# Threshold steps of a top-k search: from GpSimd to ScalarE, behind each count

## The chip, the cores and the metric

The kernel runs on one core of a Trainium2 chip. The metric is the device time of one execution in microseconds (us). The kernel before was timed in three runs; one more execution was profiled.

## The reference

The program is one step of a one-layer decoder. A prompt of 1024 tokens and 64 sample tokens go through an input projection, a state-space group and an attention group, an output projection and a mixture of 64 experts. What matters here is the attention group: an indexer scores all keys for each query, and attention runs over the best 256 of the causal ones only.

```python
dots = jnp.einsum('bthd,bsd->bths', qi, ki).astype(jnp.float32) * IDX_DIM ** -0.5
sc = jnp.einsum('bths,bth->bts', jax.nn.relu(dots), wi.astype(jnp.float32)) * N_IDX_HEADS ** -0.5
sc = jnp.where((key_pos[None, :] <= tpos[:, None])[None], sc, -jnp.inf)
_, idx = lax.top_k(sc, n_sel)                     # n_sel = 256
```

## The kernel before

The prompt's queries form 8 tiles of 128 rows; tile i has (i + 1) x 128 keys. Tiles 0 and 1 have at most 256 keys and need no search. The others are searched for a threshold, the 256th largest score of each row: each score becomes a 32-bit integer that sorts like the score, split into a high and a low half of 16 bits, and a binary search of 16 + 16 steps finds the threshold's bits. Each step counts the keys of a row that reach a candidate and moves the candidate up or down.

The index stage is `index_phase`, from about 408 to 579 us. It has one block of code for each engine; the engines run their blocks side by side, each in the order written, and wait for one another on semaphores. Every stage ends with a barrier of all engines, and the next one, `prompt_attention_phase`, starts behind it. In the second part of the index stage, from about 463 us, three things go on:

- VectorE searches tiles 2, 3 and 4 (`EARLY`), with counts and steps of its own (`KeySearch.bit`, line 1562 and following). It prepares the keys of tiles 5 and 6 (`SIGNED`), narrows them to the low halves after step 16 (`SignSearch.narrow`, lines 1662 to 1673, called behind its own step 20), and marks the chosen keys of all five tiles (`mark`, lines 1595 to 1621). Before it marks tile 5 it waits for that tile's last step (`last_bit`, line 1679). It ends the stage with four copies out of PSUM and one addition (lines 1422, 1424).
- ScalarE counts for tiles 5 and 6 by signs. `sign_count` (line 1699) is one activation over all keys of a tile: the sign of (key - candidate), with the row's sum taken by the accumulator. The candidate, negated, is in `nb`, which has two columns that are used in turn. The profile shows each count as an ACTIVATE, which writes to a buffer nobody reads (`eh` for tile 5 with 768 keys, `sel` for tile 6 with 896), and a read of the accumulator of 128x1.
- GpSimd takes the steps. `sign_step` has two operations of 128x1: line 1708 compares the sum with `least` and gives the step's size or zero, and line 1711 writes the next `nb`. The following count of that tile waits for it on the semaphore `stepped`.

The counts of both tiles alternate (`sign_order`): tile 5 step 0, tile 6 step 0, tile 5 step 1, and so on, 64 in all. They are dealt out to eight batches of eight. In each batch ScalarE first copies two banks of transposed keys of one of the eight sample sequences out of PSUM (line 1323), then does its eight counts. TensorE transposes the keys of one bank (line 1474) once the bank before was copied. After each fourth batch ScalarE and TensorE do the scores of four sample sequences in turns (lines 1490, 1336, 1498). GpSimd also fetches the keys of the sample sequences with indirect DMAs (line 1242), those of sequence b + 3 behind the eight steps of batch b.

A third search by signs, that of the sample's 64 rows, runs in `prompt_attention_phase` with the same `sign_count` and `sign_step`. ScalarE's table of functions is loaded when a function is needed that the present one lacks.

Of the kernel before, what the change touches and what calls it, by code (L numbers as in the profile page):

```python
# [22 lines left out]
ACT = mybir.ActivationFunctionType  # L23
# [22 lines left out]
TOPK = 256  # L46
# [30 lines left out]
def new_sem(nc, name):  # L77
    HELD.append(nc.alloc_semaphore(name))
    return HELD[-1]
# [1080 lines left out]
def index_phase(nc, cst, psum, a, t, x):  # L1160

    TURN, SETS = 4, NB // 4
    with ExitStack() as ctx:
# [33 lines left out]
        sd_ps, sr_made, ws_ps = sem("sd_ps"), sem("sr_made"), sem("ws_ps")  # L1197
        bias01 = sem("bias01")
        signed = {i: sign_buffers(nc, ctx, f"signed{i}", P) for i in SIGNED}
        chain = Chain(sem("index_chain"))  # L1200

# [6 lines left out]
        sign_order = [(i, b) for half in range(2) for b in range(16 * half, 16 * half + 16) for i in SIGNED]  # L1208
        per_batch = len(sign_order) // NB
        block = ctx.enter_context(nc.Block())  # L1210

        @block.sync
        def _(sp):
            for r in range(8):
                sp.dma_start(pt[r:P:8], a["page_table"].rearrange("b j -> j b"),
                             allow_slow_non_contiguous=True).then_inc(pt_land, 16)
            for h in range(IH):
                for half in range(2):
                    sp.dma_start(qib[64 * half:64 * half + 64, h],
                                 t["qiT"][64 * (h % 2):64 * (h % 2) + 64, h // 2, SEQ:TOK]).then_inc(qib_land, 16)  # L1220

        @block.gpsimd
        def _(pool):
# [17 lines left out]
            def gather_keys(b):  # L1241
                nc.gpsimd.indirect_dma_start(
                    out=kx[:, b % KR].rearrange("p k d -> p (k d)"), out_offset=None,
                    in_=a["cache_kidx"][0].rearrange("n (r k) d -> (n r) (k d)", r=8),
                    in_offset=bass.IndirectOffsetOnAxis(ap=gidx[:, b:b + 1], axis=0)).then_inc(kx_land[b % KR], 16)
# [42 lines left out]
                nc.gpsimd.affine_select(out=diag, in_=diag, pattern=[[-1, P]], compare_op=ALU.is_ge,  # L1288
                                        fill=NEG, base=0, channel_multiplier=1).then_inc(bias01, 1)
            for b in range(NB):  # L1290
                for i, at in sign_order[b * per_batch:(b + 1) * per_batch]:
                    sign_step(nc, pool, signed[i], at)
                if b + KR < NB:
                    pool.wait_ge(kxT_ps, 2 * b + 2)
                    gather_keys(b + KR)
# [4 lines left out]
        @block.scalar  # L1300
        def _(act):
            for n, (i, c0, c1) in enumerate(chunks):
                for m in range(2):
                    g = 2 * n + m
                    act.wait_ge(d_ps, g + 1)
                    if 1 <= n <= first:
                        act.wait_ge(r_used, 2 * g - 2)
                    elif n > first:
                        act.wait_ge(acc_ps, g - 2 * first - 1)
                    nc.scalar.activation(relu[:, 2 * m:2 * m + 2, 0:c1 - c0], psum[:, 2 * m:2 * m + 2, 0:c1 - c0],  # L1310
                                         ACT.Relu).then_inc(r_made, 1)

            def signs(batch):
                for i, b in sign_order[batch * per_batch:(batch + 1) * per_batch]:
                    _, _, at, wide, _ = signed_tile(x, i)
                    sign_count(nc, act, signed[i], x["find"]["lo" if b >= 16 else "hi"][:, at:at + wide],
                               x["find"]["eh" if i == SIGNED[0] else "sel"][:, KEYS - wide:], b)

            def read_keys(b, q):
                act.wait_ge(kxT_ps, 2 * b + q + 1)  # L1320
                if b >= TURN:
                    act.wait_ge(sd_ps, 5 * (b // TURN))
                nc.scalar.copy(kxT[:, b % TURN, 4 * q:4 * q + 4],  # L1323
                               psum[:, 7, :].rearrange("p (j k) -> p j k", j=4)).then_inc(kxT_read, 1)

            for s in range(SETS):
                for l in range(TURN):
                    for q in range(2):
                        read_keys(TURN * s + l, q)
                    signs(TURN * s + l)  # L1330
                for k, c in enumerate(order):
                    n, w = 5 * s + k, 512 if c < 4 else NT
                    act.wait_ge(sd_ps, n + 1)
                    if n >= 2:
                        act.wait_ge(ws_ps, n - 1)
                    nc.scalar.activation(rs[:, n % 2, 0:w], psum[:, 5 + n % 2, 0:w], ACT.Relu).then_inc(sr_made, 1)
# [176 lines left out]
class KeySearch:  # L1513
# [11 lines left out]
    def seq(self, ins):  # L1525
        self.dve.wait_ge(self.chain.sem, self.chain.did(ins))
# [104 lines left out]
class SignSearch(KeySearch):  # L1631
# [11 lines left out]
    def opened(self):  # L1643

        nc, k = self.nc, self.k
        rows, _, _, n, _ = self.regions[0]
        self.halved(0)
        nc.vector.memset(k["least"][0:rows], 2.0 * TOPK - 1.0 - n)
        nc.vector.memset(k["nb"][0:rows, 0:1], 0.5 - 32768.0).then_inc(self.keys_ready, 1)

    def narrow(self):
# [13 lines left out]
    def narrowed(self):  # L1665

        nc, k, seq = self.nc, self.k, self.seq
        rows, _, first, n, _ = self.regions[0]
        h, th, cnt, want = (k["hi"][0:rows, first:first + n], k["thr"][0:rows], k["cnt"][0:rows], k["want"][0:rows])
        seq(nc.vector.tensor_scalar(k["sel"][0:rows, 0:n], h, th, 0.0, ALU.is_gt, ALU.add, accum_out=cnt))  # L1670
        seq(nc.vector.tensor_scalar(want, cnt, -1.0, float(TOPK), ALU.mult, ALU.add))
        seq(nc.vector.tensor_scalar(k["least"][0:rows], want, 2.0, -1.0 - n, ALU.mult, ALU.add))
        nc.vector.memset(k["nb"][0:rows, 0:1], 0.5 - 32768.0).then_inc(self.keys_ready, 1)

    def last_bit(self):
# [10 lines left out]
def sign_buffers(nc, ctx, name, rows):  # L1686

    g = {n: ctx.enter_context(nc.sbuf_tensor(f"{name}_{n}", [rows, w], F32)) for n, w in (
        ("nb", 2), ("least", 1), ("sum", 1), ("over", 1), ("cnt", 1), ("want", 1), ("ge", 1), ("thr", 1), ("tlo", 1))}
    return g | {n: new_sem(nc, name + "_" + n) for n in ("keys_ready", "counted", "compared", "stepped")}  # L1690


def sign_count(nc, act, g, src, junk, b):

    if b % 16 == 0:
        act.wait_ge(g["keys_ready"], 1 + b // 16)
    if b:
        act.wait_ge(g["stepped"], b)
    nc.scalar.activation(junk, src, ACT.Sign, bias=g["nb"][:, b % 2:b % 2 + 1], accum_out=g["sum"][:]
                         ).then_inc(g["counted"], 1)  # L1700


def sign_step(nc, pool, g, b):

    here, there = g["nb"][:, b % 2:b % 2 + 1], g["nb"][:, 1 - b % 2:2 - b % 2]
    step = float(1 << (15 - b % 16))
    pool.wait_ge(g["counted"], b + 1)
    nc.gpsimd.tensor_scalar(g["over"][:], g["sum"][:], g["least"][:], step, ALU.is_ge, ALU.mult
                            ).then_inc(g["compared"], 1)
    pool.wait_ge(g["compared"], b + 1)  # L1710
    nc.gpsimd.tensor_scalar(there, here, g["over"][:], 0.5 * step, ALU.subtract, ALU.add).then_inc(g["stepped"], 1)


def signed_tile(x, i):

    n, at = (i + 1) * P, sum((j + 1) * P for j in EARLY + SIGNED if j < i)
    cols = slice(score_off(i), score_off(i) + n)
    return P, x["psc"][:, cols], at, n, x["pbias"][:, cols]
# [34 lines left out]
def prompt_attention_phase(nc, cst, psum, a, t, x, att):  # L1753
# [9 lines left out]
    with ExitStack() as ctx:  # L1763
# [16 lines left out]
        keys = {n: x["find"][n][0:NS, late_end:late_end + KEYS] for n in ("hi", "lo")}  # L1780
        junk_s = sb("junk_s", [NS, KEYS], BF16)
        keys |= sign_buffers(nc, ctx, "keys_s", NS)
        chain = Chain(sem("search_chain"))
        block = ctx.enter_context(nc.Block())

        @block.gpsimd
        def _(pool):
            pool.wait_ge(keys["keys_ready"], 1)
            for b in range(2):
                gather_sample(nc.gpsimd, x, a["cache_k"], x["kc"][b], x["kc_land"][b], b)  # L1790
            for b in range(32):
                sign_step(nc, pool, keys, b)
# [2086 lines left out]
```

## Time and profile before

| | |
|---|---|
| median of three runs | 2142.19 us (2141.01 to 2144.02) |
| the profiled execution | 2145.72 us |
| its span, from the first to the last instruction | 2144.0 us |
| TensorE matmuls busy | 1817.1 us, 85% of the span |
| VectorE busy | 973.6 us, 45% |
| GpSimd busy | 649.8 us, 30% |
| ScalarE busy | 566.7 us, 26% |
| the part of the index stage with the signs | from about 463 to 579.5 us |

The shares are means over stages of very different kinds. TensorE is the busiest engine of the whole, above all in the experts' stage from about 1270 us on. The index stage is read by itself: the busy time of each engine in a stretch of time, then the engines' instructions in order of time. In those rows the first number is the start in us from the beginning of the span, the second the duration in us; then come the engine, the line of the kernel, the operation and what it writes and reads. A bracket at the end of a row is idle time of the engine just before it, with what ended it. A name with a small q (SPq) is the engine's queue of instructions that issue DMAs.

### The profile page before, as it was taken

The page shows a single profiled execution, that of the slowest core. Times are in us where ns is not written, and L with a number is a line of the kernel's source. Part 1 is how long each engine was busy: PE and PEld are TensorE (multiplying, and loading weights), DVE is VectorE, ACT ScalarE, POOL GpSimd, SP SyncE. Part 2 cuts the span into 40 slices and gives each one's busy share as a digit, 9 for nine tenths or more (in the row PEclk, how much of TensorE's full clock was granted, in tenths as well). Part 3 has the DMA queues.
Part 4 walks back from the last instruction along what each step waited for, and adds up shares of the span by engine and source line. Part 5 has one row for each costly group of instructions (what it writes and reads, how often), then busy time and mean ns, then how long its engine had stood idle before and what let it go on. Part 6 is the DMA issues. An engine that isn't in the chain of part 4 may idle for free. (4 is left out here: it accounts for less than half of the span.)

```text
span 2144.0 us, 29192 instructions
## 1 busy us (share of the span) xinstructions
PE 1817.1 (85%) x8561; PEld 864.0 (40%) x8562; DVE 973.6 (45%) x1978; ACT 566.7 (26%) x1145; POOL 649.8 (30%) x1008
## 2 busy tenths in 40 slices
PE   5999978663486779778998979999999999998975
PEld 3755656421154346434444443333323333332322
DVE  4400048699799664236556642222222322222217
ACT  3000024247587843242211101111111111111105
POOL 0040000234311201001440025665655655555510
PEclk8999988585599699888999999999999999999987
DMA  7534020101020026454240369979899989999785
GB/s 283 146 137 139 2 65 6 35 10 40 1 79 1 1 115 279 160 187 166 109 153 30 116 261 345 362 244 360 245 325 377 314 302 308 359 357 340 247 288 225
DMA packets 107725, 402.98 MB, mean 188 GB/s; under 512 B 38409, under 2 KB 46397, under 8 KB 76286
## 3 DMA queue, kind: packets, MB, share of 16 engines
q1 hardware_dynamic: 77334, 298.98, 37.3%
q0 software_dynamic: 26704, 91.31, 15.0%
q10 hardware_dynamic: 3608, 11.68, 1.5%
q8 instruction: 44, 0.72, 0.1%
q14 instruction: 35, 0.29, 0.0%
HBM read 356.46 MB, written 63.95 MB: 196 GB/s over the span
## 5 line engine op out<-in xcount | busy, mean ns | idle before, releaser
L3534 PE MATMUL psum<-wx,hT_x 128*64 128x512 f32 x2208 | 516.2, 611 | 33.2 <-DMA wx<-in_w_e 27.3
L3534 PEld LDWEIGHTS psum<-wx,hT_x 128*64 128x64 f32 x2208 | 155.8, 140 | 331.2 <-issue 319.5
L3568 PE MATMUL psum<-wx,hidT_x 128*64 128x512 f32 x1104 | 248.7, 592 | 1.0 <-ACT hidT_x L3456 1.0
L2817 POOL DMA_INDIRECT hg<-scr_h,gather_idx x184 | 187.4, 1018 | 69.3 <-issue 67.4
L3488 DVE STREAM_TRANSPOSE hT_x<-hg 128x1024 f32<-128x1024 f32 x46 | 93.9, 2041 | 162.8 <-DMA hg<-scr_h,gather_idx 156.2
L3568 PEld LDWEIGHTS psum<-wx,hidT_x 128*64 128x64 f32 x1104 | 79.5, 137 | 158.0 <-issue 156.8
L3505 DVE TENSOR_SCALAR y_x<-psum,slot_gate 128x512 f32<-128x512 f32 x69 | 51.8, 751 | 175.1 <-PE psum L3568 140.3
L3441 POOL DMA_INDIRECT scr_acc<-y_x,add_idx x69 | 112.8, 1635 | 39.4 <-issue 39.4
L552 PE MATMUL psum<-hT,w 128*128 128x352 f32 (+1 forms) x384 | 121.5, 473 | 0.0
L2700 PE MATMUL psum<-wx 128*128 128x512 f32 x256 | 112.8, 600 | 1.6 <-PEq L2317 1.6
L3481 DVE TENSOR_TENSOR hid_x<-sa_x,psum 128x256 f32<-128x256 f32 x69 | 28.5, 413 | 180.7 <-ACT sa_x L3452 180.7
L3467 ACT ACTIVATE y_x<-psum,slot_gate 128x512 f32<-128x512 f32 x69 | 47.4, 687 | 223.2 <-PE psum L3568 187.7
L2817 POOL DMA_INDIRECT rows<-scr_h,gather_idx x88 | 89.7, 1019 | 32.9 <-issue 32.9
L552 PEld LDWEIGHTS psum<-hT,w 128*128 128x128 f32 x384 | 71.8, 190 | 53.8 <-issue 6.9
L3409 POOL TENSOR_TENSOR spare_x<-spare_x 128x1 f32<-128x1 f32 x138 | 25.9, 188 | 216.0 <-DVE y_x L3505 144.6
L3456 ACT COPY hidT_x<-psum 128x256 f32<-128x256 f32 x69 | 25.7, 372 | 248.3 <-PE psum L3542 248.3
L3452 ACT ACTIVATE sa_x<-psum 128x256 f32<-128x256 f32 x69 | 26.4, 383 | 233.8 <-PE psum L3534 233.8
L3488 DVE STREAM_TRANSPOSE hT_x<-rows 128x1024 f32<-128x1024 f32 x23 | 46.8, 2033 | 64.8 <-DMA rows<-scr_h,gather_idx 64.8
L2700 PEld LDWEIGHTS psum<-wx 128*128 128x128 f32 x256 | 48.8, 193 | 60.6 <-issue 60.6
L1943 PE MATMUL psum<-kT,qT 64*128 64x512 f32 (+3 forms) x192 | 52.1, 659 | 22.2 <-DVE mx L1824 15.3
L1956 PE MATMUL psum<-constants,sm 128*128 128x128 f32 x288 | 51.4, 311 | 15.4 <-ACT pT L1813 11.6
L1474 PE MATMUL psum<-constants,kx 128*128 128x128 f32 x64 | 16.3, 405 | 56.3 <-ACT kxT L1323 52.3
(726 smaller groups left out, 2921.5 us busy)
## 6 DMA issues: line engine op xcount, KB each, us to landing
wx<-in_w_e SPq DMA_DIRECT2D x201, 1024.0 KB
w_late<-in_w_ada SPq DMA_DIRECT2D x16, 1024.0 KB, 4.7
wa<-in_w_ada SPq DMA_DIRECT2D x8, 1024.0 KB, 7.9
xt<-in_x_prompt SPq DMA_DIRECT2D x16, 512.0 KB, 5.2
wx<-scr_acc SPq DMA_DIRECT2D x16, 512.0 KB, 8.3
scr_acc<-zero ACTq DMA_DIRECT2D x11, 512.0 KB, 5.4
wx<-in_w_out SPq DMA_DIRECT2D x2, 2048.0 KB, 12.1
scr_x<-x SPq DMA_DIRECT2D x8, 512.0 KB, 2.6
```

The lines of the kernel that those rows point to most:

```text
L552: mm = pe.matmul(bank[:, 0:c[1] - c[0]], lhs, hT[:, k, c[0]:c[1]], **flags)
L1943: mm = pe.matmul(score_banks(u)[:, c:c + w], t["qT"][rows, 2 * m + h % 2, i * P:(i + 1) * P], t["kT"][rows, m, c:c + w], start=True, stop= ...
L1956: mm = pe.transpose(psum[:, 4 + g % 2, (c - c0) * P:(c - c0 + 1) * P], sm[:, n % RING, c * P:(c + 1) * P], cst["ident"][:])
L2700: mm = pe.matmul(psum[:, 2 * (i % 2) + n, :], mixT[:, k, cols_of(i)], wo[:, k, n * 512:(n + 1) * 512], start=(k == 0), stop=(k == KD - 1))
L2817: pool.indirect_dma_start(out=dst[:, u * QLEN:(u + 1) * QLEN], out_offset=None, in_=scr["h2"].rearrange("r (q c) -> (r q) c", q=QUARTERS), ...
L3441: nc.gpsimd.indirect_dma_start(out=scr["acc"], out_offset=bass.IndirectOffsetOnAxis(ap=si[:, j % 2:j % 2 + 1], axis=0), in_=y[:, j % 2], i ...
L3467: nc.scalar.activation(y[:, par, 0:512], psum[:, 5, :], ACT.Copy, scale=r["slot_gate"][:, bass.ds(b, 1)]).then_inc(y_act, 1)
L3481: nc.vector.tensor_tensor(hid[:], sa[:, par], psum[:, 2 + par, FE:2 * FE], ALU.mult).then_inc(hid_made, 1)
L3488: nc.vector.transpose(hT[:, par].rearrange("p k (u i) -> p u k i", u=QUARTERS), hg[j].rearrange("p (u i k) -> p u k i", u=QUARTERS, k=KD)) ...
L3505: nc.vector.tensor_scalar(y[:, par, 512:D], psum[:, 6, :], r["slot_gate"][:, bass.ds(b, 1)], None, ALU.mult).then_inc(y_dve, 1)
L3534: mm = pe.matmul(psum[at, 2 + par, :].rearrange("p (j f) -> p j f", j=2), hT[:, par, k, at], w13[:, :, k], start=(k == 0), stop=(k == KD - 1))
L3568: mm = pe.matmul(psum[at, 5 + c, :], hidT[:, k, at], w2[:, k, c * 512:(c + 1) * 512], start=(k == 0), stop=(k == 1))
```

## The change

For tiles 5 and 6 a new function `sign_count_step` takes the place of `sign_count`, and GpSimd's calls of `sign_step` leave the index stage. ScalarE does the count as before, waits for its own sum, takes the sign of (sum + `less`) and then writes the next `nb` as an activation with the function identity, a scale of minus half the step, and the old `nb` as bias. `less` is 0.5 - `least`, so that the sign is +1 where the sum reaches `least` and -1 where it doesn't. ScalarE waits for its own operations on the semaphores `counted` and `compared`; the wait on `stepped` before a count is gone. VectorE sets `less` in `opened` and `narrowed`, which the search of the sample's rows uses too; that search keeps `sign_count` and `sign_step` on ScalarE and GpSimd.

```diff
             for b in range(NB):
-                for i, at in sign_order[b * per_batch:(b + 1) * per_batch]:
-                    sign_step(nc, pool, signed[i], at)
                 if b + KR < NB:
                     pool.wait_ge(kxT_ps, 2 * b + 2)
                     gather_keys(b + KR)
...
-                    sign_count(nc, act, signed[i], x["find"]["lo" if b >= 16 else "hi"][:, at:at + wide],
+                    sign_count_step(nc, act, signed[i], x["find"]["lo" if b >= 16 else "hi"][:, at:at + wide],
...
         nc.vector.memset(k["least"][0:rows], 2.0 * TOPK - 1.0 - n)
+        nc.vector.memset(k["less"][0:rows], 0.5 - (2.0 * TOPK - 1.0 - n))
...
         seq(nc.vector.tensor_scalar(k["least"][0:rows], want, 2.0, -1.0 - n, ALU.mult, ALU.add))
+        seq(nc.vector.tensor_scalar(k["less"][0:rows], want, -2.0, 1.5 + n, ALU.mult, ALU.add))
...
+def sign_count_step(nc, act, g, src, junk, b):
+
+    here, there = g["nb"][:, b % 2:b % 2 + 1], g["nb"][:, 1 - b % 2:2 - b % 2]
+    half = 0.5 * float(1 << (15 - b % 16))
+    if b % 16 == 0:
+        act.wait_ge(g["keys_ready"], 1 + b // 16)
+    nc.scalar.activation(junk, src, ACT.Sign, bias=here, accum_out=g["sum"][:]).then_inc(g["counted"], 1)
+    act.wait_ge(g["counted"], b + 1)
+    nc.scalar.activation(g["over"][:], g["sum"][:], ACT.Sign, bias=g["less"][:]).then_inc(g["compared"], 1)
+    act.wait_ge(g["compared"], b + 1)
+    nc.scalar.activation(there, g["over"][:], ACT.Identity, bias=here, scale=-half).then_inc(g["stepped"], 1)
```

## Rows read from the trace of the kernel before

**Rows 1.** Busy time by stretch; columns are the five engines, granted clock, DMA share, GB/s.
```profile
464.00:505.00 41.00, 9.66 (x45) 5.25 (x44) 39.81 (x142) 35.51 (x71) 22.72 (x65) 0.50 0.13 39
...
520.00:561.00 41.00, 8.03 (x40) 4.24 (x40) 33.55 (x100) 35.38 (x72) 25.52 (x64) 0.52 0.04 13
```

**Rows 2.** ScalarE in order of time, counts (columns: start, duration, engine, line, operation).
```profile
469.32 1.04 ACT L1699 ACTIVATE sel<-hi,signed_nb 128x896 bf16<-128x896 uint16 x1
470.27 0.19 ACT L1699 ACTIVATION_READ_ACCUMULATOR sel<-hi,signed_nb 128x1 f32 x1
470.36 0.92 ACT L1699 ACTIVATE eh<-hi,signed_nb 128x768 bf16<-128x768 uint16 x1
```

**Rows 3.** ScalarE in order of time, where batches begin and end.
```profile
484.40 0.56 ACT L1323 COPY kxT<-psum 128x512 f32<-128x512 f32 x1
...
495.06 0.56 ACT L1323 COPY kxT<-psum 128x512 f32<-128x512 f32 x1
...
505.21 1.06 ACT L1336 ACTIVATE rs<-psum 128x512 f32<-128x512 f32 x2
...
518.26 0.58 ACT L1323 COPY kxT<-psum 128x512 f32<-128x512 f32 x1 [2.63 <-PE psum L1474]
...
538.10 0.56 ACT L1323 COPY kxT<-psum 128x512 f32<-128x512 f32 x1
...
550.32 0.56 ACT L1323 COPY kxT<-psum 128x512 f32<-128x512 f32 x1
...
560.69 1.06 ACT L1336 ACTIVATE rs<-psum 128x512 f32<-128x512 f32 x2
```

**Rows 4.** GpSimd in order of time, steps of the threshold.
```profile
470.55 0.30 POOL L1708 TENSOR_SCALAR signed_over<-signed_sum,signed_least 128x1 f32<-128x1 f32 x1 [0.33 <-ACT sel L1699]
470.94 0.30 POOL L1711 TENSOR_SCALAR signed_nb<-signed_nb,signed_over 128x1 f32<-128x1 f32 x1
...
551.31 1.37 POOL L1708 TENSOR_SCALAR signed_over<-signed_sum,signed_least 128x1 f32<-128x1 f32 x1
```

**Rows 5.** ScalarE in order of time, in the last stage of the kernel.
```profile
2104.41 0.19 ACT L3696 ACTIVATION_READ_ACCUMULATOR wx<-wx,st 128x1 f32 x1
2104.63 0.29 ACT L3701 ACTIVATE st<-st,eps 128x1 f32<-128x1 f32 x1
2105.15 0.29 ACT L3703 ACTIVATE st<-st 128x1 f32<-128x1 f32 x1 [0.23 <-DVE st L3747]
2105.48 1.24 ACT L3705 ACTIVATE wx<-wx,st 128x1024 f32<-128x1024 f32 x1
2106.63 0.19 ACT L3694 ACTIVATE st<-st 128x1 f32<-128x1 f32 x1
```

**Rows 6.** All engines and VectorE in order of time, end of the index stage.
```profile
554.27 0.33 DVE L1621 TENSOR_SCALAR pbias<-sel 128x640 bf16<-128x640 bf16 x1
560.64 0.15 DVE L1679 TENSOR_SCALAR signed_tlo<-signed_nb 128x1 f32<-128x1 f32 x1 [6.05 <-POOL signed_nb L1711]
...
570.80 1.95 PE L1498 MATMUL psum<-rs,wm 128*32 128x512 f32 x4
...
575.70 3.57 DVE L1422 COPY ssc_key<-psum 64x512 f32<-64x512 f32 x4
```

**Rows 7.** VectorE in order of time, the narrowing of tiles 5 and 6.
```profile
505.46 0.15 DVE L1662 TENSOR_SCALAR signed_thr<-signed_nb 128x1 f32<-128x1 f32 x1
...
511.11 0.06 DVE L1673 MEMSET signed_nb<- 128x1 f32 x1
```

**Rows 8.** ScalarE in order of time, two neighbouring table loads.
```profile
19.71 1.28 ACT L214 ACT_TABLE_LOAD   x1
...
579.55 1.28 ACT L1913 ACT_TABLE_LOAD   x1 [8.43 <-PEq L1163]
```

**Rows 9.** SyncE's DMA queue in order of time, around the index stage.
```profile
413.86 5.08 SPq L1219 DMA_DIRECT2D qib<-qiT  x8
780.63 5.46 SPq L2088 DMA_DIRECT2D vn<-vk  x8
```

More of the change, by code:

```diff
@@ L1688, in sign_buffers @@
     g = {n: ctx.enter_context(nc.sbuf_tensor(f"{name}_{n}", [rows, w], F32)) for n, w in (
-        ("nb", 2), ("least", 1), ("sum", 1), ("over", 1), ("cnt", 1), ("want", 1), ("ge", 1), ("thr", 1), ("tlo", 1))}
+        ("nb", 2), ("least", 1), ("sum", 1), ("over", 1), ("cnt", 1), ("want", 1), ("ge", 1), ("thr", 1), ("tlo", 1), ("less", 1))}
     return g | {n: new_sem(nc, name + "_" + n) for n in ("keys_ready", "counted", "compared", "stepped")}
```

## The prediction

> **What bounds the kernel now.** I first read the busy time by stretch and then ScalarE (ACT) in order of time. While the two tiles are searched by signs, ACT is busy 35.5 us of the 41 us from 464 and 35.4 us of the 41 us from 520 [rows 1]. TensorE's granted clock is 0.50 and 0.52 there, at or near its lower level of 1.2 GHz, and TensorE is busy for 9.7 and 8.0 us only; it waits for ACT. A batch of this loop is two copies of transposed keys, with a wait for TensorE between them, and eight counts. In the counts ACT doesn't wait: a count of tile 6 starts at 469.32, the read of its accumulator follows at 470.27, and the next count, of tile 5, starts at 470.36, 0.09 us after the read began and before it has ended [rows 2]. The threshold's steps run meanwhile on GpSimd (POOL), two of 0.30 us for each count [rows 4]: the round trip from the end of the read at 470.46 through 470.55 and 470.94 to 471.24 is about 0.8 us, 0.9 us with the way back, and the other tile's count, 0.92 or 1.04 us, covers it. So the loop goes at the pace of ACT's own instructions.
>
> POOL does hold ACT up in three of the eight batches. A batch without such a wait takes 10.15 us (495.06 to 505.21). The one from 484.40 takes 10.66, the one from 538.10 takes 12.22 and the one from 550.32 takes 10.37 us [rows 3], which makes 0.5 + 2.1 + 0.2 = 2.8 us; POOL's two small operations are longer there, one of them 1.37 us instead of 0.30 [rows 4].
>
> At the end of the stage VectorE (DVE) is next in line. It has finished the other three tiles at 554.6, waits for the last step of tile 5 until 560.64, marks tiles 5 and 6, and starts at 575.70 the copies with which the stage ends [rows 6]. TensorE's last products end at 572.75, so DVE ends the stage.
>
> **What the change does to ACT's loop.** Removed: 128 operations of POOL, none of which ACT waits for except for the 2.8 us. Added: 128 activations of 128x1 on ACT, in line behind the counts, each waiting for the operation before it on the same engine. The trace of before has the same pattern in its last stage, where ACT sums squares, waits for its own sum and takes a root with a bias from memory [rows 5]. There, from the start of the accumulator's read (2104.41) to the start of the small operation that waits for it (2104.63) it is 0.22 us. A small operation with one operand from memory lasts 0.29 us, and an operation that waits for it starts 0.33 us after its start (2105.15 to 2105.48). One that doesn't wait starts 0.09 us before its predecessor ends (2105.48 + 1.24 = 2106.72 against 2106.63), so 0.20 us after the start of an operation of 0.29 us. The sign and the scaled step both take one such operand (the bias).
>
> For each count: read to sign 0.22, sign to step 0.33, step to the next count 0.20, together 0.75 us, where now 0.09 us lie between the read and the next count. That is **0.66 us more for each count**, and 64 x 0.66 = **42.2 us**. The count itself keeps its length. It loses its wait on the stepped semaphore, and what follows it in ACT's queue (the other tile's count, the copies of the keys for TensorE) comes later by the same 0.66 us. TensorE waits for these copies already.
>
> **What is given back.** The 2.8 us of waits on POOL go. At the end, DVE's mark of tile 5 starts 0.05 us before ACT leaves the loop (560.64 against 560.69) [rows 3, 6]. Now the last step of tile 5 lies before the last count of tile 6: that count, its sign and step take 0.95 [rows 2] + 0.22 + 0.33 + 0.20 = 1.70 us, the step of tile 5 ends 0.09 us into it, and the handover to DVE costs some 0.1 us (ACT to POOL takes 0.09, from 470.46 to 470.55 [rows 2, 4]). So DVE starts 1.5 us before ACT leaves the loop, **1.5 us** of lead where it had none.
>
> **What is hidden, and by what.** The loop's first half ends at 505.21 + 32 x 0.66 - 0.5 = 525.8 instead of 505.21. DVE's narrowing of the two tiles, which starts at 505.46 and hands over the last keys at 511.11 [rows 7], then waits for the 16th step of tile 5 until about 524.3. With two more small operations (about 0.2 us each, an estimate from the 0.15 us row there) it is done at about 530.3. ACT asks for these keys after the copies that start at 518.26 [rows 3] + 20.6 = 538.9, so 8 us are left. DVE's work from there to its own wait is 554.6 - 511.1 = 43.5 us and ends at 573.8. The signs of tile 5 end at about 598.5, so 25 us are left. The stall of DVE in the middle costs nothing. TensorE's tail ends 12.1 us after ACT leaves the loop, which is at 560.69 + 42.2 - 2.8 = 600.1, so at 612.2. DVE is done with its marks at 598.5 + 15.1 = 613.6, so it stays last, by only 1.4 us. The gathers of keys on POOL lose the steps in front of them and go out earlier. That brings nothing, since TensorE waits for ACT's copies. The sample's search keeps its steps on POOL; it gets one more memset and one more small operation on DVE in the attention stage, 0.2 us, which I count in full.
>
> **Sum.** 42.2 - 2.8 - 1.5 + 0.2 = **+38.1 us**. Nothing later can hide it: SP issues no transfer between 418.9 and 780.63 [rows 9], no weights are under way that would gain a lead, and the following stage starts behind a common barrier. The profiled execution took 2145.72 us for a span of 2144.0 us, 3.5 us over the median of 2142.19 us. From it the sum is 2183.8 us, and from the median **2180.3 us**, which I take.
>
> **The unknown in it** is the price of a wait on the engine's own semaphore in just this chain (an accumulating sign, then two of 128x1). From above, it costs 0.09 us for each of the two handovers, as ACT to POOL does [rows 2, 4], instead of 0.03: 64 x 2 x 0.06 = 7.7 us more. From below, the small operations follow with the overlap that unrelated ones have: read to sign 0.09, sign to step 0.20, step to count 0.20, which is 0.40 us for each count, 25.6 us in all, and with the lead at the end 1.2 us long, +21.8 us. I take the rows of the last stage, since there the same engine does the same thing (accumulate, wait for itself, small operation with a bias).
>
> The Trainium skill has a rule that would make it the lower end. Its page "ScalarE: Activation LUTs", section "What ACT_TABLE_LOAD costs", says that back-to-back ACTIVATEs overlap by about 93 ns. If that held for operations that wait for one another, the result would be the lower end above. The rows of unrelated operations agree with it (0.09 us), and those of dependent ones don't (0.03 us after the end, not 0.09 before it).
>
> **The rivals.**
> The overlap (lower end): ACT starts the dependent operations early. +21.8 us, **2164.0 us**. Against it is the 0.22 and 0.33 us of rows 5. Chance 0.07.
> Dearer waits (upper end): 38.1 + 7.7 = +45.8 us, **2188.0 us**. Nothing in the rows of ACT speaks for it; the handovers between engines do. Chance 0.09.
> Faster: the round trip through POOL is what holds ACT. If ACT had to sit out the whole trip behind every count (0.09 + 0.39 + 0.30 + 0.1 = 0.88 us from the read's end), the change would replace 1.07 us after the start of the read by 0.75 us, and 64 x 0.32 would give -20 us, **2122 us**. This decides where POOL's trip is longer than the other tile's count (0.92 or 1.04 us). That is so in a few steps of three batches, 2.8 us in all, and nowhere else. Chance 0.02.
> The change doesn't run as written: sign and identity lie in different function tables, and each of the 128 activations comes with a table load of 1.28 us, +164 us more, **2344 us**. Against it: between the loads at 19.71 and 579.55 [rows 8] ACT runs identity (line 470), relu, copy and sign with no load. Chance 0.01.
>
> **How the numbers follow.** My forecast has 0.80, and the four rivals 0.07, 0.09, 0.02 and 0.01; 0.01 remains for a result within 0.2% of before, which is about what a measurement of this kernel can tell from no change. The range goes from one bound of the unknown cost to the other with a microsecond outside each, 2163 to 2189 us, and leaves out the last two rivals and the remainder. Faster 0.02, same 0.01, slower 0.97.
>
> **What would show each step right or wrong.** Right: in the loop each read of the accumulator is followed after 0.22 us by the sign, after 0.33 us by the step and after 0.20 us by the next count; a batch takes about 15.4 us and all eight about the same; ACT leaves the loop near 600 us; POOL shows five gathers and no steps in the loop; DVE idles some 19 us near 505 and 25 us ahead of tile 5's mark; the next stage starts some 38 us later, at about 617 us, and all behind it keeps its length. Wrong: gaps of 0.10 or 0.20 us there, a table load in the loop, a wait of ACT for the narrowed keys near 539 us, TensorE's products ending after DVE's marks, or later stages whose granted clock or length differs.

## The result

| | before | after |
|---|---|---|
| median | 2143.11 us (4 runs, 2141.01 to 2151.79) | 2184.2 us (4 runs, 2179.68 to 2187.06) |
| ratio to before | | 1.017, 95% interval 1.0143 to 1.0198 |
| profiled execution, its span | 2145.72 us, 2144.0 us | 2184.38 us, 2182.6 us |
| ScalarE busy | 566.7 us | 603.8 us |
| GpSimd busy | 649.8 us | 604.1 us |
| first copy of keys to the end of ScalarE's loop | 464.12 to 560.69: 96.6 us | 465.15 to 600.43: 135.3 us |
| first copy of keys to the next stage's table load | 464.12 to 579.55: 115.4 us | 465.15 to 617.85: 152.7 us |

The changed kernel is slower by 1.7%, 36 us by the ratio (31 to 42); the two medians are 41.1 us apart, which lies within that interval. The two profiles put 37.3 us of the 38.6 us between their spans into the stage with the signs. 1.0 us lies ahead of it; in the seven profiles of this study the first copy of keys starts anywhere from 463.2 to 466.5 us, so 1.0 us is within what executions differ by there. From the next stage's table load to the end it is 1564.5 us before and 1564.8 us after.

### The profile page after: what moved, and what is told of

The parts are those of the page before. It is cut to its first block and busy times, and to the rows that moved or that the text cites. A ratio compares the mean times of both kernels' runs of the same rounds, so it can differ in the third digit from the quotient of the medians.

```text
span 2182.6 us, 29196 instructions
## 1 busy us (share of the span) xinstructions
PE 1820.6 (83%) x8561; PEld 867.0 (40%) x8562; DVE 974.5 (45%) x1984; ACT 603.8 (28%) x1273; POOL 604.1 (28%) x880
```

## The profile after

ScalarE in order of time, one count and its two new operations (columns as in the rows of before):

```profile
470.75 0.92 ACT L1720 ACTIVATE eh<-hi,signed_nb 128x768 bf16<-128x768 uint16 x1
471.57 0.19 ACT L1720 ACTIVATION_READ_ACCUMULATOR eh<-hi,signed_nb 128x1 f32 x1
471.79 0.29 ACT L1722 ACTIVATE signed_over<-signed_sum,signed_less 128x1 f32<-128x1 f32 x1
472.12 0.29 ACT L1724 ACTIVATE signed_nb<-signed_over,signed_nb 128x1 f32<-128x1 f32 x1
472.32 1.03 ACT L1720 ACTIVATE sel<-hi,signed_nb 128x896 bf16<-128x896 uint16 x1
```

Here stood a read of the accumulator and, 0.09 us behind its start, the next count [rows 2]. Now the sign starts 0.22 us after the read, the scaled step 0.33 us after the sign, the other tile's count 0.20 us after the step.

ScalarE in order of time, the first copy of keys, borders of batches, the end of the loop and the next stage's table load; these answer to [rows 3]:

```profile
465.15 0.58 ACT L1321 COPY kxT<-psum 128x512 f32<-128x512 f32 x1 [7.40 <-PE psum L1472]
...
480.50 0.56 ACT L1321 COPY kxT<-psum 128x512 f32<-128x512 f32 x1
...
495.83 0.56 ACT L1321 COPY kxT<-psum 128x512 f32<-128x512 f32 x1
...
526.50 1.06 ACT L1334 ACTIVATE rs<-psum 128x512 f32<-128x512 f32 x2
...
539.54 0.58 ACT L1321 COPY kxT<-psum 128x512 f32<-128x512 f32 x1 [2.62 <-PE psum L1472]
...
554.43 0.56 ACT L1321 COPY kxT<-psum 128x512 f32<-128x512 f32 x1
...
585.10 0.57 ACT L1321 COPY kxT<-psum 128x512 f32<-128x512 f32 x1
...
600.43 1.06 ACT L1334 ACTIVATE rs<-psum 128x512 f32<-128x512 f32 x2
...
617.85 1.28 ACT L1926 ACT_TABLE_LOAD   x1 [6.99 <-PEq L1163]
```

A batch takes 15.33 us (480.50 to 495.83 and 585.10 to 600.43), where one without a wait on GpSimd took 10.15 us. Seven of the eight batches take 15.33 to 15.35 us. The fifth takes 14.89 us (539.54 to 554.43), as its second copy waits 0.81 us for TensorE instead of 1.27; it was the shortest before as well (9.71 us from 518.26). The three long ones of before are gone.

VectorE in order of time: the narrowing [rows 7], the end of tile 4's mark, the wait for tile 5's last step, and the end of the marks [rows 6]:

```profile
525.01 0.15 DVE L1661 TENSOR_SCALAR signed_thr<-signed_nb 128x1 f32<-128x1 f32 x1 [18.72 <-ACT signed_nb L1724]
...
531.04 0.06 DVE L1673 MEMSET signed_nb<- 128x1 f32 x1
...
574.11 0.33 DVE L1619 TENSOR_SCALAR pbias<-sel 128x640 bf16<-128x640 bf16 x1
598.95 0.15 DVE L1679 TENSOR_SCALAR signed_tlo<-signed_nb 128x1 f32<-128x1 f32 x1 [24.52 <-ACT signed_nb L1724]
...
613.58 0.39 DVE L1619 TENSOR_SCALAR pbias<-sel 128x896 bf16<-128x896 bf16 x1
614.01 3.56 DVE L1420 COPY ssc_key<-psum 64x512 f32<-64x512 f32 x4
```

VectorE now waits in two places, for 18.72 us ahead of the narrowing and for 24.52 us ahead of tile 5's mark, where it waited 6.05 us before. Tile 5's mark starts 1.48 us ahead of ScalarE's end of the loop (600.43), where it started 0.05 us ahead.

TensorE's last products of the stage, from TensorE in order of time:

```profile
610.54 1.98 PE L1496 MATMUL psum<-rs,wm 128*32 128x512 f32 x4
```

They end at 612.52 us, 1.5 us ahead of VectorE's copies, which still end the stage.

GpSimd in order of time, three of its five operations that are left in the loop:

```profile
467.24 1.00 POOL L1242 DMA_INDIRECT kx<-in_cache_kidx,gidx  x1 [3.72 <-PE psum L1472]
482.57 0.94 POOL L1242 DMA_INDIRECT kx<-in_cache_kidx,gidx  x1 [14.32 <-PE psum L1472]
...
541.17 0.94 POOL L1242 DMA_INDIRECT kx<-in_cache_kidx,gidx  x1 [27.00 <-PE psum L1472]
```

They go out right behind TensorE's transposes, some 9 us earlier within a batch than before. It brings nothing: the second copy of a batch waits 1.27 us for TensorE, as before.

## The experiments

Theory: ScalarE's own time sets the length of the stage; an added operation costs what it takes from start to start, and an operation that waits for the one just before it loses the overlap and some 0.03 us. Rivals: dependent operations overlap too; or what counts is the trip through GpSimd; or the operations cost the same in any order. The table has the profiled stage (first copy of keys to the next stage's table load) and the timed ratio of each run.

| kernel | loop, us | stage, us | stage against before | ratio to before, 95% interval |
|---|---|---|---|---|
| before | 96.6 | 115.4 | | |
| the change | 135.3 | 152.7 | +37.3 | 1.0170 (1.0143 to 1.0198) |
| sign only on ScalarE | 113.7 | 131.8 | +16.3 | 1.0102 (1.0070 to 1.0134) |
| the change, in pairs | 117.2 | 136.2 | +20.7 | 1.0093 (1.0057 to 1.0128) |
| one tile at a time, steps on GpSimd | 152.1 | 167.5 | +52.1 | 1.0246 (1.0216 to 1.0276) |
| one tile at a time, steps on ScalarE | 142.9 | 158.9 | +43.5 | 1.0211 (1.0182 to 1.0240) |
| before, counts in gaps | 92.4 | 111.3 | -4.1 | 0.9991 (0.9977 to 1.0005) |

**Half of the change.** Only the sign of the sum goes to ScalarE.

```diff
     act.wait_ge(g["counted"], b + 1)
     nc.scalar.activation(g["over"][:], g["sum"][:], ACT.Sign, bias=g["less"][:]).then_inc(g["compared"], 1)
-    act.wait_ge(g["compared"], b + 1)
-    nc.scalar.activation(there, g["over"][:], ACT.Identity, bias=here, scale=-half).then_inc(g["stepped"], 1)
...
+    pool.wait_ge(g["compared"], b + 1)
+    nc.gpsimd.tensor_scalar(there, g["over"][:], -half, here, ALU.mult, ALU.add).then_inc(g["stepped"], 1)
```

> Half of the change: the sign of the sum runs on ScalarE behind each count, the scaled step stays on GpSimd, and a count waits for the step again. Theory (ScalarE's own time sets the loop, and each operation costs its start-to-start time): read to sign 0.22 us, sign to the next count 0.20 us, so 0.33 us more per count than before, 64 x 0.33 = 21.1; GpSimd's trip is now covered by the other tile's count and sign, so the 2.8 us of waits go; the last step of tile 5 comes 0.7 us earlier against the loop's end. Together +18 us against before. Rival overlap (dependent operations start 0.09 us before the end): 0.20 us per count, +9.5 us. Rival round trip (what counts is whether GpSimd is in the loop): little change against before, as the trip is still there.

ScalarE in order of time, a read, the sign, the next count, and the borders of one batch:

```profile
468.96 0.19 ACT L1722 ACTIVATION_READ_ACCUMULATOR eh<-hi,signed_nb 128x1 f32 x1
469.18 0.29 ACT L1725 ACTIVATE signed_over<-signed_sum,signed_less 128x1 f32<-128x1 f32 x1
469.38 1.02 ACT L1722 ACTIVATE sel<-hi,signed_nb 128x896 bf16<-128x896 uint16 x1
...
488.65 0.56 ACT L1323 COPY kxT<-psum 128x512 f32<-128x512 f32 x1
...
501.37 0.57 ACT L1323 COPY kxT<-psum 128x512 f32<-128x512 f32 x1
```

The sign follows the read after 0.22 us and the next count follows the sign after 0.20 us. A batch takes 12.72 us, 2.57 more than before, so 0.32 us for each count (0.33 expected). ScalarE has no wait on GpSimd left. The stage is 16.3 us longer (18 expected), and the interval of the ratio, +15 to +29 us, holds 18 but not the 9.5 us of the overlap. That GpSimd is still in the loop changes nothing: the round trip isn't what costs.

**The same operations in pairs.** The operations stay the same. Their order changes, so that each waits for one that is not its neighbour, and each count also waits on `stepped` for its tile's step. In short form, with the three operations of a tile as names:

```diff
-    count(5, b); sign(5, b); step(5, b); count(6, b); sign(6, b); step(6, b)
+    count(5, b); count(6, b); sign(5, b); sign(6, b); step(5, b); step(6, b)
```

> The same three operations per count on ScalarE as in the changed kernel, in another order: count 5, count 6, sign 5, sign 6, step 5, step 6, so that no operation has to wait for the one just before it; all waits for correctness stay. Theory: of the 0.65 us per count, 0.25 us is waiting for the own result before (0.22 instead of 0.09, 0.33 instead of 0.20), and 0.40 us is the two operations themselves. In pairs a count costs 0.40 us more than before: 64 x 0.40 = 25.6, less the 2.8 us of waits on GpSimd, no lead at the end: +23 us against before, some 15 us less than the changed kernel. Rival (the operations cost what they cost in any order): +38 us as the changed kernel.

ScalarE in order of time, two counts with their signs and steps (a row with x2 has both tiles' operations), and the borders of one batch:

```profile
472.13 0.19 ACT L1724 ACTIVATION_READ_ACCUMULATOR eh<-hi,signed_nb 128x1 f32 x1
472.22 1.03 ACT L1724 ACTIVATE sel<-hi,signed_nb 128x896 bf16<-128x896 uint16 x1
473.15 0.19 ACT L1724 ACTIVATION_READ_ACCUMULATOR sel<-hi,signed_nb 128x1 f32 x1
473.24 0.47 ACT L1728 ACTIVATE signed_over<-signed_sum,signed_less 128x1 f32<-128x1 f32 x2
473.61 0.47 ACT L1733 ACTIVATE signed_nb<-signed_over,signed_nb 128x1 f32<-128x1 f32 x2
473.99 0.92 ACT L1724 ACTIVATE eh<-hi,signed_nb 128x768 bf16<-128x768 uint16 x1
...
492.41 0.57 ACT L1324 COPY kxT<-psum 128x512 f32<-128x512 f32 x1
...
505.47 0.57 ACT L1324 COPY kxT<-psum 128x512 f32<-128x512 f32 x1
```

The sign now starts 0.09 us after the second read, and the four small operations start some 0.19 us apart: two of them last 0.47 us together, and the next pair starts 0.37 us after the first. A batch takes 13.06 us, 2.91 more than before, 0.36 us for each count instead of the 0.65 of the change. So of the 0.65 us, 0.36 us is the two operations and 0.28 us is waiting for the operation before. The stage is 20.7 us longer than before (23 expected, with 0.40 us for each count) and 16.6 us shorter than that of the change, with the same operations; the interval of the ratio, +12 to +27 us, lies below that of the change. The rival, that the operations cost the same in any order, falls. The Trainium skill's page "ScalarE: Activation LUTs", section "What ACT_TABLE_LOAD costs", puts the overlap of back-to-back activations at about 93 ns. The trace agrees for unrelated ones (0.28 us long, 0.19 us apart); one that waits for its neighbour starts 0.33 us after the neighbour's start instead, with no overlap.

**One tile at a time, with the steps on GpSimd and on ScalarE.** Two runs test the case for which the change would pay: the counts don't alternate, so that no other count covers the trip.

```diff
-        sign_order = [(i, b) for half in range(2) for b in range(16 * half, 16 * half + 16) for i in SIGNED]
+        sign_order = [(i, b) for half in range(2) for i in SIGNED for b in range(16 * half, 16 * half + 16)]
```

The second run has this edit in the changed kernel, with a wait of each count for its tile's step before.

> The kernel before with one edit: the counts don't alternate between the tiles; in each half all 16 of tile 5 come first, then all 16 of tile 6. Theory: now the round trip through GpSimd is not covered: 1.07 us from the start of the accumulator's read to the next count instead of 0.09 in 56 of the 64 counts (at the end of each batch the copies of keys cover it), +55 us; GpSimd's longer steps add up to 4 us; at the end tile 5 is long marked, so that TensorE's products set the end, -3 us. Together +52 to +60 us. Rival (ScalarE is not what sets the stage): within 10 us of before.

> The changed kernel with the same edit of the order, tile 5 first and then tile 6, and a wait of each count for its tile's step before. Theory: 0.22 + 0.33 + 0.33 = 0.88 us from the read's start to the next count in 56 counts (+44 us), 0.75 us in 8 (+5 us), no waits on GpSimd (-3 us), end as in the run with the steps on GpSimd in this order (-3 us): +44 us against the kernel before, and some 12 us faster than the same order with the steps on GpSimd. So the change pays where one tile is searched at a time. Rival (the steps are simply dearer on ScalarE): 38 us slower than that run.

With the steps on GpSimd: ScalarE in order of time, a read and the next count, and ScalarE's waits on GpSimd in the whole loop (us in total, times, longest):

```profile
469.18 0.19 ACT L1699 ACTIVATION_READ_ACCUMULATOR eh<-hi,signed_nb 128x1 f32 x1
470.19 0.94 ACT L1699 ACTIVATE eh<-hi,signed_nb 128x768 bf16<-128x768 uint16 x1 [0.82 <-POOL signed_nb L1711]
...
ACT eh L1699 <- POOL signed_nb L1711: 27.3, 28, 1.8
ACT sel L1699 <- POOL signed_nb L1711: 25.1, 28, 2.5
```

With the steps on ScalarE: ScalarE in order of time, from a read to the next count, and VectorE in order of time, its copies at the end of the stage:

```profile
469.69 0.19 ACT L1722 ACTIVATION_READ_ACCUMULATOR eh<-hi,signed_nb 128x1 f32 x1
469.91 0.29 ACT L1724 ACTIVATE signed_over<-signed_sum,signed_less 128x1 f32<-128x1 f32 x1
470.24 0.29 ACT L1726 ACTIVATE signed_nb<-signed_over,signed_nb 128x1 f32<-128x1 f32 x1
470.56 0.94 ACT L1722 ACTIVATE eh<-hi,signed_nb 128x768 bf16<-128x768 uint16 x1
...
619.89 3.57 DVE L1420 COPY ssc_key<-psum 64x512 f32<-64x512 f32 x4 [4.09 <-PE psum L1496]
```

On GpSimd the trip shows in full: 1.00 to 1.05 us from read to next count in 46 of the 56 counts, up to 2.71 us in the others, and 52.4 us of waits in all. On ScalarE the same distance is 0.87 us. Against before, the stage is 52.1 us longer with the steps on GpSimd (52 to 60 expected) and 43.5 us longer with the steps on ScalarE (44 expected). So in this order the steps on ScalarE save 8.6 us (12 expected; the trip was put at 1.07 us, 56 x 0.06 = 3.4 us too much). The timed medians, 2198.99 and 2191.69 us, say the same: every run of the first kernel (2194.51 us at least) is longer than every run of the second (2193.13 us at most), though the intervals of their ratios to before overlap. The rival, that steps are simply dearer on ScalarE, would have made it 38 us slower and falls. The last row shows that in this order VectorE waits 4.09 us for TensorE's products: tile 5 was marked long before.

**Counts in ScalarE's gaps.** If ScalarE's time sets the stage, the kernel before should gain where ScalarE waits for TensorE between the products of the first four sequences. These waits, from ScalarE in order of time in the kernel before:

```profile
509.69 0.60 ACT L1336 ACTIVATE rs<-psum 128x512 f32<-128x512 f32 x1 [3.41 <-PE psum L1490]
513.39 0.60 ACT L1336 ACTIVATE rs<-psum 128x512 f32<-128x512 f32 x1 [3.11 <-PE psum L1490]
```

The edit, cut to the counts' places:

```diff
+        SIZES, GAPS = (7, 7, 7, 6, 8, 8, 8, 8), (0, 0, 3, 2, 0)
...
                 for k, c in enumerate(order):
                     n, w = 5 * s + k, 512 if c < 4 else NT
+                    if s == 0:
+                        at = ends[TURN - 1] + sum(GAPS[:k])
+                        signs(at, at + GAPS[k])
                     act.wait_ge(sd_ps, n + 1)
```

> The kernel before, steps on GpSimd, with five of the first 32 counts moved into idle time of ScalarE: between the products of the first four sample sequences it waits for TensorE for 3.4 and 3.1 us, and three and two counts go there; the first four batches have 7, 7, 7 and 6 counts. Theory (ScalarE's own time sets the loop and DVE has 6 us of idle time ahead of tile 5's mark): ScalarE leaves the loop 5 us earlier, VectorE's narrowing starts about 1.5 us later, and the stage ends 4 to 5 us earlier: about -4.5 us, 2138 us. Rival (the copies and products between TensorE and ScalarE are delayed by the counts in between, or VectorE is next in line): 0 to -2 us.

ScalarE in order of time, the evictions around the gaps, the border of the last batch and the loop's end, and VectorE in order of time, the narrowing and tile 5's mark:

```profile
502.61 1.06 ACT L1341 ACTIVATE rs<-psum 128x512 f32<-128x512 f32 x2
...
507.08 0.60 ACT L1341 ACTIVATE rs<-psum 128x512 f32<-128x512 f32 x1 [0.44 <-PE psum L1495]
...
510.79 0.60 ACT L1341 ACTIVATE rs<-psum 128x512 f32<-128x512 f32 x1 [1.18 <-PE psum L1495]
...
545.29 0.56 ACT L1325 COPY kxT<-psum 128x512 f32<-128x512 f32 x1
...
558.97 1.06 ACT L1341 ACTIVATE rs<-psum 128x512 f32<-128x512 f32 x2
...
509.48 0.15 DVE L1667 TENSOR_SCALAR signed_thr<-signed_nb 128x1 f32<-128x1 f32 x1 [1.53 <-POOL signed_nb L1716]
...
558.92 0.15 DVE L1684 TENSOR_SCALAR signed_tlo<-signed_nb 128x1 f32<-128x1 f32 x1 [0.31 <-POOL signed_nb L1716]
```

The five counts fit: the waits in front of the evictions shrink from 3.41 to 0.44 us and from 3.11 to 1.18 us, and the evictions keep their distances. From the first copy of keys to the fifth batch it is 5.8 us less. The last two batches take 10.60 and 13.68 us instead of 12.22 and 10.37, together 1.7 us more, as ScalarE waits longer for GpSimd (3.5 us in the loop instead of 1.9). So the loop is 4.1 us shorter, not 5. VectorE waits only 0.31 us ahead of tile 5's mark, so it is next in line and little more can be had this way. The stage is 4.1 us shorter, as expected, but the timed ratio can't tell that from no change: the interval goes from -5 to +1 us. A version that is clearly faster than the kernel before is not shown.

## Why the prediction was right, point by point

The time (2184.2 against 2180.3 us) and the sum (+36 by the ratio, +37.3 us in the stage, against +38.1) are within the range. The time lies 3.9 us above the forecast although the stage grew by less than the sum. The forecast starts from 2142.19 us, the median of three runs; the runs of the same kernel made with the experiments have medians of 2147.07 us (7 runs) and 2147.89 us (17 runs), so its start was some 5 us low. The steps:

- **What bounds the stage.** ScalarE, as predicted. The five kernels that lengthen its loop by 17.1 to 55.6 us lengthen the stage by 16.3 to 52.1 us, and one that shortens it by 4.1 us shortens the stage by as much.
- **The cost of a count.** Predicted 0.66 us, measured 0.65 us: (15.33 - 10.15) / 8. The three distances taken from the last stage of the kernel [rows 5], 0.22, 0.33 and 0.20 us, stand in the loop to a hundredth. 64 counts make 41.4 us (42.2 predicted).
- **What lies in it.** Here the bound from below was mis-sized. It put two small operations that wait for nothing at 0.40 us per count; the run in pairs has 0.36. So the waits on the neighbour cost 0.28 us per count, 18 us of the 41, where the bound implied 0.26. The total is untouched.
- **What is given back.** The waits on GpSimd: the loop grew by 38.7 us, 2.7 less than 41.4 (2.8 predicted). The lead at the end: 1.43 us more than before (1.5). Together 41.4 - 2.7 - 1.4 = 37.3 us, the growth of the stage.
- **What is hidden.** VectorE waits 18.7 and 24.5 us (19 and 25 predicted). It hands over the last narrowed keys at 531.04 (530.3), 8.5 us ahead of the copies at 539.54 behind which ScalarE asks for them. TensorE's products end 1.5 us ahead of VectorE's marks and copies (1.4).
- **What follows.** The next stage starts at 617.85 us (about 617), and the rest of the kernel keeps its length to 0.3 us, within which the 0.2 us counted for the attention stage can't be told.
- **The rivals.** The overlap falls: dependent operations start 0.03 us after the end of the one before, in 64 counts. Dearer waits fall by the same rows. A table load does not occur in the loop. The round trip through GpSimd costs no more than the 2.8 us of waits in the order of this kernel; with one tile at a time it is exposed, and the same two operations are then the cheaper ones by 8.6 us. The step that sized this trip (1.07 us) was 0.06 us too long for most counts.

## What to carry to other kernels

A step that another engine takes in the shadow of the next piece of work costs little (2.8 us of waits in 64 counts here); moved onto the engine that sets the pace it costs its full time from start to start, however small its tile (41.4 us here). A chain of tiny operations on one engine pays for each wait on its neighbour (0.28 us here for two operations), so if it has to be there, two chains should be interleaved. Before such a move, compare the trip through the other engine with the work that covers it: the move pays only where the part left uncovered is longer than the operations on the engine itself (with one tile at a time 1.01 us from read to next count against 0.87; with two in turn 0.09 against 0.75).

## What the runs showed of the hardware

GpSimd's operations on 128x1 elements, 0.30 us long in most steps, take up to 1.37 us [rows 4] in the kernel before. The long ones make the three long batches of before, and the long last batch of the run with counts in gaps. They fall where VectorE narrows keys (its own three tiles from 488.2 to 492.7 us, tiles 5 and 6 from 505.46 us) or marks (538.8 to 554.6 us). That VectorE's work lengthens them is read from these times alone; no run tested it, and what in that work would do it stays open. With the steps on ScalarE, whose small operations keep 0.29 us throughout, the three long batches are gone.
